# First normalisation inside the even projection: value block first, tile by tile

## What was changed

The normalisation has no block of its own any more: `norm_project_even` holds both. The order of the weight blocks becomes V, Q, FACQ, GA, CK, GB. Before V's tile i TensorE turns tile i + 1; V's tile i needs only the tokens of its own tile. All of V's weights are loaded at once, in two transfers of 1 MB, into the place that Q's results take later; the tables `ident` and `ln_even` are loaded ahead of the others. The token tiles, the scaled tiles and the turned ones lie in buffers that the decay uses later, and the turned tiles in the upper banks of the accumulators.

The unit "fa" is gone. Its 16 columns stand beside the query latents in the block FACQ (400 columns), made token by token and turned by one small transpose for each tile. The units "f" and the exponentials move from V's tiles to GA's.

```diff
-    blocks = [(C_Q, 512), (C_V, VW), (C_GA, VW), (C_CQ, QL), (C_CK, KVROW), (C_GB, VW)]
+    Q, V, GA, FACQ, CK, GB = range(6)
+    blocks = {V: (C_V, VW), Q: (C_Q, 512), FACQ: (C_FA, RANK + QL), GA: (C_GA, VW), CK: (C_CK, KVROW), GB: (C_GB, VW)}
+    turn = list(blocks)
...
+        xs = (qm[:, 0, 0:DM], qm[:, 1, 0:DM], km[:, 0, 0:DM])
+        xn = (e[:, 0:DM], g[:, 0:DM])
+        whole = [t.rearrange("p (k n) -> p k n", n=P) for t in (km[:, 1, 0:DM], end[:, 0:DM])]
...
+        pt = [z[:, 1:3, :].rearrange("p a n -> p (a n)").rearrange("p (k n) -> p k n", n=P) for z in pz]
+        fat = pz[0][0:RANK, 1:3, :].rearrange("p a n -> p (a n)"), pz[1][0:RANK, 1, 0:NS]
...
-        units = [(0, f) for f in range(4)] + [("fa", 0), (1, 0), (1, 1), ("f", 0), (1, 2), (1, 3), (1, 4)]\
-            + [("f", 1)] + [(1, t) for t in range(5, TILES)] + [(b, t) for b in range(2, 6) for t in range(TILES)]
+        units = [(V, t) for t in range(TILES)] + [(Q, f) for f in range(4)] + [(FACQ, t) for t in range(TILES)]\
+            + [(GA, 0), (GA, 1), ("f", 0), (GA, 2), (GA, 3), (GA, 4), (GA, 5), ("f", 1), (GA, 6), (GA, 7), (GA, 8)]\
+            + [(b, t) for b in (CK, GB) for t in range(TILES)]
...
+                x(0)
+                load_first(sp)
+                x(1)
+                for i in range(2):
+                    half = slice(i * KC // 2, (i + 1) * KC // 2)
+                    sp.dma_start(raw_v[:, half, :], w_even[:, half, C_V:C_V + VW]).then_inc(v_in[i], 16)
+                x(2)
+                load_constants(sp)
+                x(3)
...
-                for m, k, c0, n in chunks:
-                    if m == PARTS + KC:
+                gains(0)
+                for m in range(KC // 2):
+                    low_w(m)
+                low_x(0)
+                for m in range(KC // 2, KC):
+                    low_w(m)
+                for t in range(1, TILES):
+                    gains(t)
+                    low_x(t)
+                prepare_constants(dve)
+                for m in range(KC, len(chunks)):
+                    if m == KC * turn.index(GA) + PARTS:
                         floor(0)
                         dve.wait_ge(scaled, 4)
                         floor(1)
...
+                turn_x(0)
                 for u, (b, i) in enumerate(units):
+                    if b == V and i + 1 < TILES:
+                        turn_x(i + 1)
...
+                    if b == FACQ and i >= 1:
+                        turn_fa(i - 1)
+                    if (b, i) == (GA, 0):
+                        turn_fa(PT)
...
+                square(0)
+                square(1)
+                norm(0)
+                for _ in range(KC // 2):
+                    high()
+                for t in range(TILES):
+                    if t + 2 < TILES:
+                        square(t + 2)
+                    if t + 1 < TILES:
+                        norm(t + 1)
+                    high_x(t)
+                    if t == 0:
+                        for _ in range(KC // 2):
+                            high()
+                    if t >= 1:
+                        keep_v(t - 1)
...
-                        if (b, i) in ((1, 2), (1, 6)):
-                            exps(0 if i == 2 else 1)
+                        if (b, i) in ((GA, 3), (GA, 7)):
+                            exps(0 if i == 3 else 1)
```

## What the kernel has to compute

```python
def rmsnorm(x, g):
    y = xf * lax.rsqrt(jnp.mean(xf * xf, axis=-1, keepdims=True) + EPS)
    return (y * g.astype(F32)).astype(x.dtype)

z = rmsnorm(x, ln) @ w_in
q_a, k_a, v_a, g_a, f_a, c_q, c_kv, k_r, g_b = jnp.split(z, np.cumsum(EVEN_SPLITS)[:-1].tolist(), axis=-1)
logf = (jax.nn.log_sigmoid((f_a @ w_f2 + b_f).astype(F32)) / GLA_TAU)...
```

## The kernel as it stood

| | |
|---|---|
| median of three runs | 2015.01 us (2014.49 to 2017.31) |
| span of the profiled execution | 2011.2 us |
| normalisation block | from 0 to about 41 us |
| projection, first matmul to last | 49.4 to about 357.9 us |
| PE busy / DVE / ACT / POOL over the span | 89% / 52% / 37% / 18% |

### Its profile

How to read it: one execution, slowest core, us unless ns; L and a number is a source line. 1 busy time by engine, 2 the same in 40 slices (tenths; PEclk the granted TensorE clock), 3 DMA queues, 4 the chain that set the end, 5 groups by cost and what they waited for, 6 DMA issues and landing times. The chain is left out here.

```text
span 2011.2 us, 30614 instructions
## 1 busy us (share of the span) xinstructions
PE 1787.9 (89%) x10530; PEld 1507.0 (75%) x10530; DVE 1055.6 (52%) x1978; ACT 736.7 (37%) x1580; POOL 355.0 (18%) x534
## 2 busy tenths in 40 slices
PE   3999999667969987999999999997698899999799
PEld 2986887444547774998888888886487888888587
DVE  4133000575656774575775765766522656557611
ACT  6233111223522231454544544543322454554200
POOL 1000000322300001332232232230110222133300
PEclk9999999888979995999999999999799899999899
DMA  4201221402010002321232232230421011012221
GB/s 129 74 21 58 68 74 59 137 18 64 10 67 1 1 1 68 81 63 48 55 87 54 52 87 54 54 85 3 151 85 55 26 47 47 23 47 78 86 94 52
DMA packets 133515, 118.93 MB, mean 59 GB/s; under 512 B 48241, under 2 KB 114754, under 8 KB 133250
## 3 DMA queue, kind: packets, MB, share of 16 engines
q1 hardware_dynamic: 128018, 109.61, 19.2%
q10 hardware_dynamic: 5360, 7.59, 1.1%
HBM read 98.23 MB, written 18.91 MB: 58 GB/s over the span
## 5 line engine op out<-in xcount | busy, mean ns | idle before, releaser
L1548 PE MATMUL pg_k<-keys_queries,latents_high 128*128 128x288 f32 x2048 | 375.8, 305 | 0.0
L1548 PEld LDWEIGHTS pg_k<-keys_queries,latents_high 128*128 128x128 f32 x2048 | 296.0, 189 | 0.4 <-issue 0.4
L1665 DVE TENSOR_REDUCE ss<-sq_p 128x8 f32<-128x512 f32 x256 | 174.7, 682 | 145.5 <-ACT sq_p L1615 145.0
L2119 PE MATMUL rg_z<-x_odd_high,rg_w_parts 128*128 128x364 f32 (+1 forms) x960 | 242.3, 332 | 8.5 <-DVE x_odd_low L210 8.5
L1615 ACT ACTIVATE sq_p<-pg_k 128x512 f32<-128x512 f32 x256 | 153.0, 598 | 230.7 <-PE pg_k L1548 222.2
L1548 PE MATMUL pg_k<-keys_queries,latents_low 128*128 128x288 f32 x1024 | 219.9, 296 | 0.0
L2119 PEld LDWEIGHTS rg_z<-x_odd_high,rg_w_parts 128*128 128x128 f32 x960 | 172.0, 190 | 10.7 <-issue 10.1
L1548 PEld LDWEIGHTS pg_k<-keys_queries,latents_low 128*128 128x128 f32 x1024 | 163.7, 188 | 0.0
L2119 PE MATMUL rg_z<-x_odd_low,rg_w_parts 128*128 128x364 f32 (+1 forms) x480 | 158.5, 330 | 0.0
L456 PE MATMUL pz<-w_even_high,x_even_high 128*128 128x512 f32 (+5 forms) x360 | 135.2, 375 | 12.5 <-DVE w_even_low L210 6.4
L1660 DVE TENSOR_TENSOR latents_low<-pg_c,latents_high 128x256 fp32r<-128x256 f32 x256 | 107.7, 421 | 49.4 <-ACT latents_high L1608 45.5
(11 more groups left out here) (375 smaller groups left out, 3300.2 us busy)
## 6 DMA issues: line engine op xcount, KB each, us to landing
cp<-in_cache_ckv SPq DMA_DIRECT2D x256, 128.0 KB, 2.0
w_even<-in_w_in_even SPq DMA_DIRECT2D x32, 256.0 KB, 2.6
wu<-in_w_in_odd SPq DMA_DIRECT2D x10, 512.0 KB, 3.9
wg<-in_w_in_odd SPq DMA_DIRECT2D x10, 512.0 KB, 5.1
norm_xs<-in_x_p SPq DMA_DIRECT2D x8, 512.0 KB, 3.6
kr<-in_cache_kr SPq DMA_DIRECT2D x256, 16.0 KB, 1.8
out_w<-in_w_out_even SPq DMA_DIRECT2D x8, 512.0 KB, 4.6
out_res<-in_x_p SPq DMA_DIRECT2D x8, 512.0 KB, 4.4
```

What stands on the lines that cost most here:

```text
L1548: mm = pe.matmul(pk[p % 2][:, a, 0:WIDE + HQ // 2], w[:, p % CS, k, :], WQ[:, b % 2, k, s, a, :], start=(m == 0 and k == 0), stop=(m == 2 ...
L1665: dve.tensor_reduce(ss[:, p // NPG % 2, p % NPG, :], sq[:, p % 2, :, :], X, ALU.add).then_inc(summed, 1)
L2119: mm = pe.matmul(pz[z][:, j, 0:m], w[:, k, :], x[:, k, t0:t0 + m], start=(k == 0 and part == 0), stop=(k == KC - 1 and part == 2))
```

## Expected

TensorE, 89% busy, was taken as the limit outside its idle times. Gains of 32 us at the start and 12 from fa, less 10, 3 and smaller terms, gave 31.3: 2015.0 to 1983.7 us, range 1973 to 1995.

## Measured

The changed kernel takes 1982.37 us (median; 1975.22 to 1983.05), the kernel before 2015.55 (2014.49 to 2017.31). Forecast were 1983.7 us and a range of 1973 to 1995.

The account below looks back on a forecast made before the run.

Parts of the forecast that it names:

- Q, FACQ: Q's four units 48.1 us; FACQ 39.4 plus 1.6 for small transposes; borders about nothing, fa unit's 12.04 gone.
- CK: Block after GA: 28.4 us plus 15 for weights behind the decay's second half, GA's last copy and clock return.
- V, with the seven turns behind its first matmul: V block: first tile 7.6 us with ten low-level matmuls, seven turns of 1.2, eight tiles of 5.60; no waits.
- GA with the f units: GA block: 50.4 us for tiles, 5.1 for f units, 5.5 for its start; ending at 228.2.
- The start: Before V: first V matmul near 17.3 us instead of 49.42 for Q's; 16 if transfers finish earlier, 21 at worst.
- 3.7 MB at 400 GB/s: Transfers ahead of and including the third tile: 9.4 us, so that tile lands near 12.5.
- GA's allowance: At GA's start: 5.5 us for border losses such as waits, between ends of 2.7 and 7.6.
- Table loads: On CK's chain: 1.28 us per load, next activation 0.02 later; the skill's 2.66 would add 2.8, giving 1986.5.
- (1): Rival at the early tiles: start costs 4 us more and clock 4 more, total 1992; chance 0.14.
- (2): Rival at CK: its wait is not paid, CK loses only 2.7 to 5 us, total 1972; chance 0.10.
- (3): Rival in V: normalisation runs in series with matmuls, giving back 30 us, total 2013; chance 0.04.
- (4): Rival in V: whole stage at 1.2 GHz, eight tiles cost 43 us more, total 2027; chance 0.04.

Follow-up runs that it names:

- e0: The changed kernel run again unaltered, in the first group of experiments: 1987.3 us, ratio 0.985 to the kernel before.
- e11: The changed kernel run again unaltered, in the third group of experiments: 1982.17 us, ratio 0.9838 to the kernel before.
- e5: Changed kernel with first ACT and DVE steps reordered, so the third tile is not waited for ahead of V: 1982.72 us, ratio 0.9814.
- e8: Changed kernel with e5's edits plus dummy identity transposes on TensorE around the first turn: 1976.78 us, ratio 0.9833.
- e1: Changed kernel with all nine tiles normalised, turned and split before V's first matmul, so no overlap: 2010.06 us, ratio 0.9959.
- e2: Changed kernel with the unit fa back behind Q, query latents 384 columns wide, no small transposes: 1991.83 us, ratio 0.9854.
- e3: Changed kernel with the second f unit, and its exponentials, one GA tile earlier: 1979.18 us, ratio 0.9804.
- e6: Changed kernel with GA's tiles copied without SiLU, so fewer table loads; GA's values are wrong: 1984.7 us, ratio 0.9844.
- e4: Changed kernel with order V, Q, FACQ, CK, GA, GB; decay's first half beside CK, second early in GA: 1974.97 us, ratio 0.9779.
- e10: e4 repeated in the third group, beside the unaltered changed kernel: 1972.85 us, ratio 0.979 to the kernel before.
- e9: Changed kernel with the edits of e4 and e8 together: 1973.87 us, ratio 0.9806 to the kernel before.

## Afterwards

### Why the prediction was right, step by step

| step | predicted | after | repeats e0, e11 |
|---|---|---|---|
| V's first matmul | 17.3 | 18.55 | 18.94, 19.22 |
| V, with the seven turns behind its first matmul | 60.8 | 57.45 | 57.67, 58.23 |
| Q | 48.1 | 48.53 | 48.55, 49.21 |
| FACQ | 41.0 | 40.87 | 40.87, 40.88 |
| GA with the f units | 61.0 | 60.25 | 60.24, 60.30 |
| CK | 43.4 | 43.06 | 43.15, 43.17 |
| GB | 55.0 | 54.99 | 55.11, 55.18 |
| end of the projection | 326.6 | 323.70 | 324.53, 326.19 |

- **The start.** The place was right, 1.3 us were missing. ACT had the third tile at 14.10, where 12.5 was forecast; from there to V's first matmul it is 4.45, where 4.7 was counted. The step that failed in size is "3.7 MB at 400 GB/s": from 4 to 13 us the profile has 350 GB/s with the DMA engines full, which makes 1.2 of the 1.6. The stretches of after (busy times, granted clock, DMA share, GB/s):

```profile
4.00:13.00 9.00, 1.94 (x8) 1.57 (x8) 1.54 (x2) 5.53 (x9) 1.58 (x4) 1.00 1.00 350
207.00:210.50 3.50, 3.50 (x10) 2.74 (x10) 1.32 (x1) 1.74 (x2) 0.00 (x0) 0.56 0.03 9
240.00:244.00 4.00, 3.24 (x13) 3.24 (x14) 0.69 (x1) 1.62 (x4) 0.00 (x0) 0.50 0.59 145
```

- **V** was priced too high by 3.3. A turn cost 0.79, not 1.2, which is 2.9 over seven turns: the row for four transposes in 0.66 holds the modelled end of the last one, and starts would have told the rate. And V's first tile had 1 matmul at the low level behind the first in this profile where 10 were counted in all (6.21 us against 7.6); e0 had 2, e11 5, e5 and e8 7, e1 9. The ten were a high price, the profile of after a lucky one. The rest of V cost 0.9 more than counted. That no tile of V waits was right.
- **Q, FACQ.** Right to 0.4 in after; e11's Q, with a wait for weights, was 1.1 longer than forecast. The fa unit's 12 and the 3 that the wider block pays back are confirmed by e2's 9.1 net. The turn of fa waited 1.1 us for the copy of its last tile, ahead of GA's second tile, as one of the waits in GA's allowance.
- **GA** came within 0.8, but for another reason: 7 to 8 matmuls behind the second f unit ran at the low level (granted 0.56 from 207 to 210.5), which did not happen before, and the rest cost less.
- **CK.** 15 were forecast, 14.7 came (43.06 less 28.4). The parts: waits of 2.51, 2.09 and 1.38 for weights in the first tile and 3.40 for GA's last copy, 9.4 in all; some 24 matmuls are 0.24 apart where others are 0.13, another 2.6 (granted clock 0.50 from 240 to 244), and the rest is the border and the restarts after each wait. The copy of GA's last tile came 33.1 behind DVE's first step of the half (206.97 to 240.11), as forecast. GA's three tiles behind the second f unit took 18.9 (206.79 to 225.65), not 16.8, so CK lost a little less in front. e3 confirms the cause: move the unit, and two of the three waits for weights go.
- **Table loads.** 1.28 us and the next activation 0.01 behind it (238.82, 240.11), as in the earlier trace rows. The Trainium skill, page "ScalarE: Activation LUTs", section "What ACT_TABLE_LOAD costs", has 2.66 for a switch; this trace does not agree. e6 gives 1.45 to 1.5 for a load taken out.
- **The rivals.** (1) Half true for the start (18.6 to 19.2), not for the clock. (2) fell: CK's wait is paid. (3) fell: e1 shows what no overlap would cost, and V's tiles are 6.47 apart. (4) fell: past the first matmuls all of V's are 0.23 apart. The Trainium skill, page "TensorE: Matmul & The Clock Gate", section "A second HAM failure mode: psum-queue depth-cycling", tells of a clock that swings between accumulator groups; V shows no such swing.
- **Behind the projection** 0 was taken, and the profile has 3.6 less. That is no effect of the change as far as the runs tell: the unaltered change gave 1652.0 and 1649.8 in its other profiles, a little above before's 1648.7. The medians' difference of 33.2 is near the 34.2 of the projection.
- **Luck.** The path was right at each step, but the total came nearer than its terms: the forecast is 1.3 off at the median and 2.9 at the projection's end, where the start's 1.3 too little and V's 3.3 too much have cancelled in part.

What stays open is what sets the number of matmuls at the low level in a given run; no run was made for it alone.

### What to carry to other kernels

A serial prologue is best hidden in the block that needs the least of it: here a tile-wise block behind the first tile, and the profile's own prices (tile period, turn, in-order engines' sums) gave its worth within 3 us. When work moves to a later place on an in-order queue, count the time from its trigger to the end of the block it delays; one tile more between them gave 4.5 us at the projection's end (e3). The halves apart gave 8 to 10, of which 3 came at a start that the new order of the blocks may have eased (e4, e10). Time won ahead of the first matmul is worth less than it looks when the next tile's steps do not come sooner with it (e5, e8).

### What the runs showed of the hardware that was not expected

- The granted clock reads 1.00 at the head of a profile while the matmuls' distances show the low level: in before the first rows of three 364-column matmuls are 0.91 apart (50.49 to 51.40) in a stretch read as 1.00, and 0.50 apart later. The same holds for V's start in e1, e3, e5 and e6 (1.00, with 6 to 9 matmuls 0.43 apart). Only in e8 and e9, where the dummies ran ahead, did the column show the low level there (0.52 and, from 15.9 to 19, 0.65). At a profile's head distances tell the level.
- Behind the second f unit, six matmuls that contract over 16 rows in 2.1 us, the clock was granted at 0.56 (207 to 210.5 in after) with 6 to 8 matmuls at the low level, in after and in e0, e3, e5, e8 and e11; but not in before (144 to 150, 1.00), e1, e2 or e6. No run tells why.
- Dummy transposes brought the clock up for the turns, and it fell all the same under V's first matmuls, behind idles of 1.88 and 1.12 us on TensorE.
